# Reading strided tokens straight into the compression products of a sparse-attention block

## What was changed

`window` and its VectorE sums go away. The products read the tokens of `cmpT[k]` in place, one column every 16 tokens (64 bytes). The position terms are multiplied on their own: behind the 63-column products of a group come as many products of one column, with the same weights, summed in column 64 of the same bank. ScalarE copies that column to SBUF and adds it as the bias of its evacuation. The key products also wait for the first value copy (`v_tok`).

```diff
@@ -1046,7 +1046,7 @@
         TURNS = max(2 * (SU + 5), N0 + UALL + 4)
         EARLY, LAST_GATE = [0, 1, 1, 2, 2, 3, 3, 4], TURNS - 2
         wcmp = [at("wcmp_k", 128.5, [CL, ND]), at("wcmp_v", 16, [CL, ND])]
-        window = at("window", 144.5, [CL, 64])
+        cpos = scal(288, 2)
         cmpT = [at(f"cmpT{i}", 152.5 + 4 * i, [T]) for i in range(2)]
         sv_tok = at("sv_tok", 32, [4, TB, P])
         kslc, kwin = at("kslc", 80.25, [T]), at("kwin", 84.25, [T])
@@ -1249,12 +1249,19 @@
             nc.vector.tensor_copy(dst[:, first:TB].rearrange("p t n -> p (t n)"), pair(2)[:, first * P:T]).then_inc(v_tok, 1)
 
         def pe_compress(pe, k):
-            pe.wait_ge(win_ok, k + 1)
+            pe.wait_ge((cmp_in, cmp_v_in)[k], (32, 16)[k])
             pe.wait_ge(wc_in[k], 16)
+            if k == 0:
+                pe.wait_ge(v_tok, 1)
             for l in range(CL):
                 for g in range(NG):
                     r = slice(ND * g, ND * g + ND)
-                    last = nc.tensor.matmul(PS[r, (0, 7)[k], 0:NCMP], wcmp[k][r, l], window[r, l, 0:NCMP],
+                    nc.tensor.matmul(PS[r, (0, 7)[k], 0:NCMP], wcmp[k][r, l], cmpT[k][r, l:l + CS * (NCMP - 1) + 1:CS],
+                                     start=(l == 0), stop=(l == CL - 1))
+            for l in range(CL):
+                for g in range(NG):
+                    r = slice(ND * g, ND * g + ND)
+                    last = nc.tensor.matmul(PS[r, (0, 7)[k], 64:65], wcmp[k][r, l], posT[r, k, l:l + 1],
                                             start=(l == 0), stop=(l == CL - 1))
             last.then_inc(kc_done, 1)
 
@@ -1307,14 +1314,16 @@
             if h == 2:
                 act.wait_ge(zeros_ok, 3)
                 act.wait_ge(kc_done, 1)
-                nc.scalar.activation(kcT[:, 0:NCMP], PS[:, 0, 0:NCMP], ACT.Copy).then_inc(kc_evac, 1)
+                astep(nc.scalar.activation(cpos[:, 0:1], PS[:, 0, 64:65], ACT.Copy))
+                nc.scalar.activation(kcT[:, 0:NCMP], PS[:, 0, 0:NCMP], ACT.Identity, bias=cpos[:, 0:1]).then_inc(kc_evac, 1)
             if h == 3:
                 CV.wait(act, 0, "shifted")
                 CA.done(nc.scalar.activation(sc[:], sc[:], ACT.Exp))
             if h == 4:
                 act.wait_ge(kc_done, 2)
+                astep(nc.scalar.activation(cpos[:, 1:2], PS[:, 7, 64:65], ACT.Copy))
                 nc.scalar.activation(vcT[:, :, 0:NCMP], PS[:, 7, 0:NCMP].unsqueeze(1).to_broadcast([P, 2, NCMP]),
-                                     ACT.Copy).then_inc(kc_evac, 1)
+                                     ACT.Identity, bias=cpos[:, 1:2]).then_inc(kc_evac, 1)
             if h == 5:
                 act.wait_ge(vc_tr, 1)
                 nc.scalar.activation(vc[:], PS[:, 7, P:2 * P], ACT.Copy).then_inc(vc_ok, 1)
@@ -1322,14 +1331,6 @@
                 CA.done(nc.scalar.activation(pcT[:].rearrange("p h n -> p (h n)"), PS[:, 6, :], ACT.Copy))
 
         tt, red = nc.vector.tensor_tensor, nc.vector.tensor_reduce
-
-        def dve_window(dve, k):
-
-            for half in range(2):
-                ins = tt(window[:, 16 * half:16 * half + 16, 0:NCMP],
-                         cmpT[k][:, 16 * half:16 * half + 16 * NCMP].rearrange("p (n s) -> p s n", s=CS),
-                         posT[:, k, 16 * half:16 * half + 16].unsqueeze(2).to_broadcast([P, 16, NCMP]), ALU.add)
-            ins.then_inc(win_ok, 1)
 
         def dve_cmp(dve, h):
             sc4 = sc[:].rearrange("p (g m) n -> p g m n", g=NG)
@@ -1347,18 +1348,12 @@
                 dstep(nc.vector.reciprocal(ort, ort))
                 dstep(tt(o_own[:], o_own[:], overd(ort), ALU.mult))
                 dve_values(dve, 1)
-                dve.wait_ge(cmp_in, 32)
-                dve_window(dve, 0)
             if h == 1:
                 dve_values(dve, 2)
                 dve_values(dve, 3)
                 dstep(tt(o_own[:], o_own[:], overh(normg[:]), ALU.mult))
                 dstep(tt(o_own[:], o_own[:], z_tok[:], ALU.mult))
             if h == 3:
-                dve.wait_ge(kc_done, 1)
-                dve.wait_ge(cmp_v_in, 16)
-                dve_window(dve, 1)
-
                 dve.wait_ge(n_in, 16)
                 CP.wait(dve, 0, "scores")
                 dstep(tt(sc4, PS[:, 0:2, 256:512].rearrange("p g (m n) -> p g m n", m=NM), over8("cneg"), ALU.add))
```

More of the change, by code:

```diff
@@ L1079, in build @@
         ncst = lambda n: consts[:, NI[n][0]:NI[n][1]]
-        (n_in, cmp_in, win_ok, k_in, vraw_in, v_tr, v_tok, kc_done, kc_evac, vc_tr, vc_ok, zeros_ok, o_sq, o_sum,
+        (n_in, cmp_in, k_in, vraw_in, v_tr, v_tok, kc_done, kc_evac, vc_tr, vc_ok, zeros_ok, o_sq, o_sum,
          mask_ok, mask_all) = (sem(n) for n in (
-             "n_in", "cmp_in", "win_ok", "k_in", "vraw_in", "v_tr", "v_tok", "kc_done", "kc_evac", "vc_tr",
+             "n_in", "cmp_in", "k_in", "vraw_in", "v_tr", "v_tok", "kc_done", "kc_evac", "vc_tr",
              "vc_ok", "zeros_ok", "o_sq", "o_sum", "mask_ok", "mask_all"))
```

## The program it belongs to

```python
CMP_LEN, CMP_STRIDE = 32, 16
n_cmp = (s - CMP_LEN) // CMP_STRIDE + 1                  # 63
gidx = (jnp.arange(n_cmp) * CMP_STRIDE)[:, None] + jnp.arange(CMP_LEN)[None, :]
kc = jnp.einsum('bnlgd,lde->bnge', k_cmp[:, gidx] + cmp_pk[:, None, :], cmp_wk)
vc = jnp.einsum('bnlgd,lde->bnge', v_cmp[:, gidx] + cmp_pv[:, None, :], cmp_wv)
s_cmp = jnp.einsum('bsghd,bngd->bghsn', qh, kc)
...                                                      # masked softmax over n -> p_cmp
o_cmp = jnp.einsum('bghsn,bngd->bsghd', p_cmp, vc)
...                                                      # p_cmp also ranks blocks of 64 tokens, top 8 are attended
```

## The kernel as it stood

| what | before |
|---|---|
| median of 3 runs | 783.55 us |
| the profiled execution's own time | 783.77 us |
| its span, slowest core (core 1) | 782.0 us |
| spans of the 8 cores | 771.9 to 782.0 us |
| TensorE busy (matmul) | 690.5 us, 88% |
| VectorE busy | 438.1 us, 56% |
| ScalarE busy | 283.4 us, 36% |
| TensorE in the chain that ended last | 76% |
| VectorE in the chain that ended last | 13% |
| granted TensorE clock, mean of core 1 | 0.943 |
| granted clock, 450 to 460 us, 460 to 471 us, 482 to 487 us | 0.63, 1.00, 1.00 |

### One profiled run, no edit

One profiled execution on the slowest core, in us unless ns is written; L12 is line 12 of the kernel. 1 busy time (PEld: TensorE's weight loads), 2 busy tenths in 40 slices (PEclk: granted clock), 3 DMA queues, 4 the chain that ended last, 5 costly groups with the idle time before them and its releaser, 6 DMA issues.

```text
span 782.0 us, 9792 instructions; the slowest of 8 cores (771.9 to 782.0 us)
## 1 busy us (share of the span) xinstructions
PE 690.5 (88%) x4055; PEld 529.5 (68%) x4055; DVE 438.1 (56%) x599; ACT 283.4 (36%) x365; POOL 95.0 (12%) x56
## 2 busy tenths in 40 slices
PE   2869999999796999999969689699899986699996
PEld 1736888887675787887858455366476775488885
DVE  2433255366896523252403176886865358789984
ACT  3432125234111211112121223556432284577772
POOL 0011323232011123111110000010400000000000
PEclk9969999999898999999979779899999998799999
DMA  8592011010123121121040593532224099599990
GB/s 252 174 275 104 27 54 58 28 54 28 60 62 81 62 61 55 55 86 51 8 182 18 172 346 108 211 81 77 59 54 162 0 248 368 217 302 325 326 362 29
DMA packets 31068, 103.28 MB, mean 132 GB/s; under 512 B 12416, under 2 KB 13104, under 8 KB 24880
## 3 DMA queue, kind: packets, MB, share of 16 engines
q1 hardware_dynamic: 31024, 102.65, 40.7%
HBM read 94.65 MB, written 8.00 MB: 131 GB/s over the span
## 4 chain that ended last, share of the span: by engine, by line
PE 76%; DVE 13%; DMA 6%; ACT 2%; issue 2%; SPq 0%; PEldq 0%; DVEq 0%; PEld 0%; ACTq 0%
PE PS L683 15%; PE PS L1701 13%; PE PS L244 13%; PE PS L1146 6%; PE PS L779 5%; PE PS L1423 3%; PE PS L1445 3%; PE PS L452 2%; PE PS L1480 2%; PE PS L784 2%; DMA own_raw<-in_w_own 2%; PE PS L1431 1%; DMA staged<-staging 1%; PE PS L379 1%; PE PS L810 1%
## 5 line engine op out<-in xcount | busy, mean ns | idle before, releaser
L1687 DVE TENSOR_TENSOR late_lo<-ring,late_hi 128x2048 fp32r<-128x2048 f32 x41 | 93.4, 2289 | 11.2 <-ACT late_hi L1683 11.1
L683 PE MATMUL PS<-hT_hi,w_hi 128*128 128x512 f32 (+1 forms) x224 | 89.9, 401 | 0.0
L683 PE MATMUL PS<-hT_hi,w_lo 128*128 128x512 f32 (+1 forms) x224 | 89.7, 400 | 0.0
L683 PE MATMUL PS<-hT_lo,w_hi 128*128 128x512 f32 (+1 forms) x224 | 89.6, 400 | 0.0
L1683 ACT ACTIVATE late_hi<-ring 128x2048 fp32r<-128x2048 f32 x41 | 78.3, 1916 | 19.4 <-PE PS L1701 11.1
L229 POOL CAST w_hi<-w_raw 128x1024 fp32r<-128x1024 f32 x23 | 24.2, 1054 | 322.7 <-PE PS L683 182.3
L231 POOL TENSOR_TENSOR w_lo<-w_raw,w_hi 128x1024 fp32r<-128x1024 f32 x23 | 59.3, 2578 | 1.8
L1146 PE MATMUL PS<-gate_raw,h_own 128*128 128x512 f32 x96 | 50.2, 652 | 0.8 <-ACT gates L1162 0.8
L683 PEld LDWEIGHTS PS<-hT_hi,w_hi 128*128 128x128 f32 x224 | 43.1, 193 | 7.8
L683 PEld LDWEIGHTS PS<-hT_hi,w_lo 128*128 128x128 f32 x224 | 42.9, 192 | 7.9
L683 PEld LDWEIGHTS PS<-hT_lo,w_hi 128*128 128x128 f32 x224 | 42.8, 191 | 7.9
(11 more groups left out here) (316 smaller groups left out, 1333.4 us busy)
## 6 DMA issues: line engine op xcount, KB each, us to landing
ring<-in_w_own SPq DMA_DIRECT2D x42, 1024.0 KB, 10.4
gate_raw<-in_w_own SPq DMA_DIRECT2D x24, 512.0 KB, 7.0
w_raw<-in_w_ctx SPq DMA_DIRECT2D x23, 512.0 KB, 3.3
own_raw<-in_w_own SPq DMA_DIRECT2D x4, 2048.0 KB, 13.8
staged<-staging SPq DMA_DIRECT2D x12, 512.0 KB, 4.7
xin<-in_x SPq DMA_DIRECT2D x8, 512.0 KB, 6.2
svraw<-staged SPq DMA_DIRECT2D x1, 2048.0 KB, 10.6
skT<-staged SPq DMA_DIRECT2D x2, 1024.0 KB, 8.4
```

Of the source, the lines that this page charges most:

```text
L683: last = nc.tensor.matmul(PS[:, 6 + half, s.start - 512 * half:512], w[b][:, k, :], r[:, k, s], start=(n == 0), stop=(n == PER_JOB - 1))
L1687: nc.vector.tensor_tensor(late_lo[i % NSPLIT][:], ring[i % NRAW][:], late_hi[i % NSPLIT][:].bitcast(F32), ALU.subtract).then_inc(late_low, 1)
```

## Measured

Change in run time: +2.8%.

| what | before | after |
|---|---|---|
| median, both measured beside each other | 784.32 us (10 runs) | 806.77 us (9 runs) |
| ratio of the two | | 1.0284, 95% interval 1.0269 to 1.0300 |
| the profiled execution's own time | 783.77 us | 806.7 us |
| span of its slowest core | 782.0 us (core 1) | 804.9 us (core 3) |
| granted TensorE clock, mean of that core | 0.943 | 0.931 |

The kernel is 22.5 us slower, 2.8%. The forecast was 793 us, with 787.5 to 799 as its range. Now and then the cores of one die run at a lower granted clock and the run takes longer (807.6 us was one of the 10, 848.04 us one of the 9): ratios, intervals and the time of the kernel with one-column products behind contiguous ones leave such runs out.

What follows compares the result with a forecast made beforehand. The prediction took TensorE to bound the opening of the attention stage. From 783.55 us it took 0.3 for the sums, added 7.8 for one-column products and 1.9 for the strided read: 793 us, 8 times in 10 between 787.5 and 799.

Steps and rivals of the forecast that it cites:

- Where the chain runs: Opening of the attention stage: waits run through TensorE from 460 to 490 us; taking 7.2 us off VectorE buys about 0.3.
- The one-column products, by themselves: Compression groups on TensorE: 128 added one-column instructions each, at 30 ns, cost 3.9 us a group, 7.8 us together.
- The forecast's reason: Small products on TensorE: weight loads set the pace; 64 columns took 96 ns against 54 at the gate products' rate.
- a case above the likeliest: One-column products on TensorE: the clock falls during them, gate products behind run at half speed; about 800 us.
- The strided read: 63-column products on TensorE: VectorE's 1.5 times would add up to 1.9 us a group; half counted, 1.9 in all.

## Afterwards

### Why the prediction was wrong

The kernel went from 784.3 to 806.8 us, a ratio of 1.0284 (1.0269 to 1.0300), where 793 us was forecast. The main cause, shown by leaving out or changing one part at a time: in this stretch the chain of waits ran through TensorE nearly without a break, and the change gave it one-column products that cost more than their own time, because TensorE's clock fell to half during them. With the one-column products alone, behind contiguous reads, the kernel was 1.7% slower than before; with the strided read alone it was 0.7% slower; with neither it took the time of before (783.4 us against 783.8).

- **Where the chain runs.** The forecast said that TensorE bounds the stretch and that taking 7.2 us of sums from VectorE buys about 0.3 us. The runs agree. With the sums gone and nothing put in their place the ratio was 0.9989 (0.9976 to 1.0002), at most 2 us.
- **The one-column products, by themselves.** The forecast said that they are no cheaper than 63-column ones, 30 ns each, 3.9 us a group. That held: a group that ran with the clock up took 3.69 us, 29 ns each, and the same group made 63 columns wide 3.73 us. The forecast's reason, that weight loads set the pace, isn't shown. It rested on the rate of the gate products, by which 63 columns would take 53 ns, while the 63-column products took 30 ns in the kernel before. The Trainium skill (TensorE: Matmul & The Clock Gate, "Wait — 56ns, not 53.3ns?") gives about 25 ns from start to start as the least at any width. The 29 ns measured here, with a weight load for each product, stay above that. But in the changed kernel the groups took 5.82 and 4.34 us, since the granted clock went from 1.00 to 0.50 inside both, and each product then took about 53 ns.
- **The step that failed: the clock was left out of the sum.** It stood in the forecast only as a case above the likeliest, about 800 us, outside the range. In the run it happened in both groups, on all eight cores. The four gate products behind each group, and four more behind the first, went from 1.93 to 3.73 us, 5.4 us in all; smaller products behind them added 0.7 us; the one-column products themselves lost 2.8 us (10.16 less 7.4 at the pace of the clock up). Together that is 8.9 us of the 22.6. The proof is a kernel in which the one-column products were made 63 columns wide: it streams more and took 797.2 us, 9 us less, with the clock at 1.00 and the gate products at 1.93 us. The Trainium skill (TensorE: Matmul & The Clock Gate, "What's actually happening") says that the chip sets the clock by how busy TensorE has been, to one of two levels, 1.2 or 2.4 GHz. The two levels are what the trace shows, 0.50 and 1.00. But the records show the engine busy without a break up to the fall and behind it; what made the difference between the two kernels was the width of the products.
- **The strided read was mis-sized.** The forecast counted 0.95 us a group, half of an upper bound of 1.9 that it took from VectorE, whose strided sum ran 1.5 times as long for each element. Measured were 3.2 us a group (3.88 to 7.09), 1.83 times, 6.4 us in all. The ratio of another engine was no bound. A look at the step would have helped: columns 8 bytes apart took 3.90 us a group, 16 bytes apart 7.39. The Trainium skill (SBUF — State Buffer, "SBUF cachelines") says that memory has lines of 16 bytes and that at least two accesses must hit a line for full bandwidth. The runs agree: at 8 bytes two columns share a line, at 16 and 64 bytes none do.
- **Put together.** 0.3 us gained, 6.4 for the stride, 7.4 for one-column products at full clock and 8.9 for the clock give 22.4 us; the kernels differ by 22.5. The forecast had 0.3, 1.9, 7.8 and nothing.

Three things stay open. Why the clock falls while the records show no idle time isn't shown; the widened products also read another tile and wrote other columns, and that wasn't varied by itself. Where in a group the clock falls isn't fixed: the first one-column group of the changed kernel took 3.8 to 6.0 us on its eight cores, and the time from the first strided product to the later score products of `pe_scores` was 54.1 to 60.2 us, against 35.8 to 36.9 us from the first 63-column product to the same place before. On three cores the clock fell after only 31 to 41 instructions, behind contiguous reads on none before the 83rd; whether the slow stream ahead brings the fall forward wasn't tried. That may be why the two costs taken alone add up to 0.7% and 1.8% over the kernel with neither, while together they cost 2.9%, though the intervals would allow for most of it. And six cores of the kernel with contiguous reads have a gap of 0.4 to 2.4 us inside a one-column group, with a late transfer of the instruction queue (so have one core of the changed kernel and two of the kernel with widened products, 0.9 to 1.3 us); it is part of that kernel's 1.7% (1.69 us on its slowest core), and its cause wasn't tested.

### What to carry to other kernels

Ask which engine ends the waits in the stretch before moving work to it: 7 us taken from an engine off the chain bought 2 us at most, by the interval, while every instruction put on TensorE in this stretch counted in full. Products of one column are as dear as products of 63, and a few microseconds of them can drop the clock and double the time of the good work behind them; a constant term may be better folded into columns that are streamed anyway, or added on an engine with time to spare, which wasn't tried here. Before letting TensorE read float32 columns in place, look at the step in bytes: 8 was free here, 16 and 64 nearly doubled the stream.

### What the runs showed of the hardware

- The granted clock fell from 1.00 to 0.50 while TensorE had work in every record (4.60 us busy of 4.60), in a run of one-column products; 128 products of 63 columns on the same weights, in the same place, kept it at 1.00. A busy share of 100% didn't keep the clock up here.
- The clock didn't come back at once: from 477.1 to 485.3 us two groups of gate products, 512 columns wide, ran at 0.50 from start to end.
- With the clock up, 64x64 float32 instructions with a weight load each took 29 ns at one column (3.69 us for a group) and 29 ns at 63 columns (3.73 us).
- Moving float32 columns 16 bytes apart took 7.39 us for 128 instructions and 64 bytes apart 7.09, 8 bytes apart 3.90, side by side 3.88.
- In runs of such small products TensorE stood still for 0.4 to 2.4 us on cores where a 16 KB transfer of the instruction queue started 5.0 us or more after the first product, in the kernel with contiguous reads; with 4.7 us there was no gap.
